# A decoder block on eight cores: ten warm-up matmuls replaced by plain fp32 matmuls of three widths

## What was changed

Two helpers stay as they are (the token turns and the bank they use). Of the loop's 24 matmuls 14 are left; behind the 12th come fourteen matmuls in plain fp32 on the same zeros: two with all 128 columns of the array, four with 64 and eight with 32. The second token turn now stands behind these.

```diff
-            for n in range(WARM_UP):
+            def plain_warm_up():
+                zero = b_hi[:, 0:4, :].bitcast(F32)
+                for tile in (P, P // 2, P // 4):
+                    for _ in range(2):
+                        for at in range(0, P, tile):
+                            nc.tensor.matmul(sum_ps[at:at + tile, 0:N], zero[:, 0, at:at + tile], zero,
+                                             start=True, stop=True)
+
+            for n in range(WARM_UP - 10):
                 last = nc.tensor.matmul(sum_ps[:, 0:N], b_hi[:, 0, :], b_hi[:, 0:4, :], start=True, stop=True)
                 if n == 6:
                     turn_tokens(0)
-                if n == 16:
+                if n == 11:
+                    plain_warm_up()
                     turn_tokens(1)
             last.then_inc(warmed_up, 1)
```

## What the kernel has to compute

```python
h = rms_norm(x, g_mix[l])
proj = jnp.einsum('bsd,dn->bsn', h, w_in[l])
cb, cc, cx, q, k, v, gate_c, gate_a = jnp.split(proj, SPLIT_POINTS, axis=-1)
conv_y = cb * causal_depthwise_conv(cc * cx, conv_w[l])
...
merged = jax.nn.sigmoid(gate_c) * conv_out + jax.nn.sigmoid(gate_a) * attn_out
x = x + jnp.einsum('bsd,de->bse', merged, w_o[l])
h = rms_norm(x, g_ffn[l])
gu = jnp.einsum('bsd,df->bsf', h, w_gate_up[l])
g_act, up = gu[..., :D_FF], gu[..., D_FF:]
x = x + jnp.einsum('bsf,fd->bsd', jax.nn.silu(g_act) * up, w_down[l])
return rms_norm(x, g_final)
```

## Where the time went without the edit

| | before |
|---|---|
| time, median of 2 runs | 268.74 us (268.58 to 268.9) |
| time of the profiled execution | 268.62 us |
| its span, slowest core (core 6) | 266.8 us |
| spans of cores 0 to 3, mean granted clock | 246.1 to 247.1 us, 0.992 to 0.999 |
| spans of cores 4 to 7, mean granted clock | 266.0 to 266.8 us, 0.885 to 0.886 |
| TensorE busy on core 6 | 259.2 us (97%) |
| VectorE, ScalarE busy on core 6 | 212.4 us (80%), 184.6 us (69%) |
| the 24 warm-up matmuls on core 6, busy | 8.1 us |

### One profiled run, no edit

The page is one execution under the profiler, slowest core; times in us unless marked ns, Lnnn a source line. Parts: engine busy times, 40 slices in busy tenths (PEclk is TensorE's granted clock), DMA queues, the critical chain, the costliest instruction groups (busy, mean ns, idle before and its releaser), DMA issues.

```text
span 266.8 us, 3444 instructions; the slowest of 8 cores (246.1 to 266.8 us)
## 1 busy us (share of the span) xinstructions
PE 259.2 (97%) x1320; PEld 208.8 (78%) x1320; DVE 212.4 (80%) x202; ACT 184.6 (69%) x201; POOL 5.9 (2%) x22
## 2 busy tenths in 40 slices
PE   7999999999999999999999999999999999999990
PEld 5888888887777777778888887888888888888880
DVE  2797399265899999965899685999899969839774
ACT  4885694657999986646865665797887668166923
POOL 0000400220000000000000000000000000000000
PEclk9998888888888888888888888889999999999999
DMA  7999999999999997698899999999999999994002
GB/s 157 325 328 335 343 337 344 349 339 330 313 340 334 350 284 249 210 290 243 262 322 348 323 327 294 283 303 322 359 334 334 340 348 351 339 322 159 0 0 79
DMA packets 12975, 77.02 MB, mean 289 GB/s; under 512 B 1568, under 2 KB 1824, under 8 KB 4256
## 3 DMA queue, kind: packets, MB, share of 16 engines
q1 hardware_dynamic: 12672, 76.48, 87.3%
q10 hardware_dynamic: 288, 0.34, 0.4%
HBM read 76.28 MB, written 0.52 MB: 288 GB/s over the span
## 4 chain that ended last, share of the span: by engine, by line
PE 96%; DVE 1%; ACT 0%; issue 0%; DVEq 0%
PE proj_ps L373 51%; PE sum_ps L393 11%; PE wide_ps L373 10%; PE turn_ps L431 5%; PE wide_ps L393 4%; PE sum_ps L445 3%; PE wide_ps L540 2%; PE sum_ps L560 2%; PE sum_ps L461 2%; PE sum_ps L480 1%; PE sum_ps L477 1%; PE sum_ps L482 1%; PE turn_ps L461 1%; PE wide_ps L461 1%; DVE x L1295 0%
## 5 line engine op out<-in xcount | busy, mean ns | idle before, releaser
L983 DVE TENSOR_TENSOR w_lo<-w_raw,w_hi 128x2048 fp32r<-128x2048 f32 (+2 forms) x74 | 156.1, 2145 | 17.7 <-ACT w_hi L717 8.3
L717 ACT ACTIVATE w_hi<-w_raw 128x2048 fp32r<-128x2048 f32 (+1 forms) x72 | 128.7, 1841 | 10.1 <-issue 10.1
L373 PE MATMUL proj_ps<-w_hi,a_hi 128*128 128x512 f32 x160 | 49.6, 437 | 0.0
L373 PE MATMUL proj_ps<-w_hi,a_lo 128*128 128x512 f32 x160 | 47.7, 424 | 0.0
L373 PE MATMUL proj_ps<-w_lo,a_hi 128*128 128x512 f32 x160 | 47.5, 423 | 0.0
L373 PEld LDWEIGHTS proj_ps<-w_lo,a_hi 128*128 128x128 f32 x160 | 33.8, 211 | 6.9
L373 PEld LDWEIGHTS proj_ps<-w_hi,a_lo 128*128 128x128 f32 x160 | 33.7, 211 | 7.0
L373 PEld LDWEIGHTS proj_ps<-w_hi,a_hi 128*128 128x128 f32 x160 | 32.3, 213 | 7.6 <-issue 1.8
L393 PE MATMUL sum_ps<-w_hi,b_hi 128*128 128x512 f32 x44 | 17.2, 391 | 0.0
L393 PE MATMUL sum_ps<-w_hi,b_lo 128*128 128x512 f32 x44 | 17.1, 389 | 0.0
L393 PE MATMUL sum_ps<-w_lo,b_hi 128*128 128x512 f32 x44 | 12.3, 389 | 0.0
(11 more groups left out here) (166 smaller groups left out, 294.3 us busy)
## 6 DMA issues: line engine op xcount, KB each, us to landing
w_raw<-in_w_stream SPq DMA_DIRECT2D x68, 1024.0 KB, 11.8
w_raw<-in_w_stream SPq DMA_DIRECT2D x12, 256.0 KB, 7.5
h_f<-in_xt_own SPq DMA_DIRECT2D x2, 256.0 KB, 4.8
hp_f<-in_xt_prev SPq DMA_DIRECT2D x2, 256.0 KB, 7.3
u_t<-in_g_final SPq DMA_DIRECT2D x1, 512.0 KB, 13.3
out_tokens<-x SPq DMA_DIRECT2D x1, 256.0 KB, 2.2
out_tokens<-x ACTq DMA_DIRECT2D x1, 256.0 KB, 2.8
masks<-in_masks SPq DMA_DIRECT2D x1, 128.0 KB, 30.5
```

The source lines that it names most:

```text
L373: last = nc.tensor.matmul(out, st[:, k, :], weights[meets_low][:, cols(k)], start=(k == 0 and j == 0), stop=(k == KT - 1 and j == len(pass ...
L717: nc.scalar.activation(w_hi[i % HI_SLOTS][:, part], w_raw[i % RAW_SLOTS][:, part], ACT.Copy).then_inc(w_hi_ready, step)
L983: V.tensor_tensor(lo, raw, hi.bitcast(F32), ALU.subtract).then_inc(w_lo_ready, end - first)
```

## A guess before measuring

TensorE was taken to bound the cores that end last, warm-up at the head of their chain. Plain matmuls +5.1 us, ten removed -2.4 us, net +2.7 us, less 0.2 us slack: 271.2 us, range 269.0 to 274.0.

## Timing with the edit

Faster: a run takes 6.2% less time than it did.

In the first comparison the changed kernel took 251.92 us (median of 9 executions, 251.39 to 272.05) and the kernel before 268.77 us (median of 8, 268.41 to 268.95). The ratio is 0.9377, 95% interval 0.9354 to 0.9401: faster by 6.2%. All 8 executions of the kernel before are, by their times, ones in which the TensorE clock of some cores fell (the profiled one of 268.62 us shows it), and the ratio leaves out the one execution of the changed kernel (272.05 us, cores 6 and 7 at a mean clock of 0.886 and 0.885) in which it fell too. A fall, in what follows, is a stretch in which a core's granted clock is 0.81.

The account below looks back on a forecast made before the run.

Parts of the forecast that it names:

- whatever lengthens the warm-up moves everything behind it: Head of the TensorE chain: the first real matmul starts at 10.32 us, right behind the last warm-up matmul.
- long split: At the first real matmul, 10.32 us: its weights and tokens were claimed ready well before, so only the warm-up delays it.
- +5.1 us for the plain matmuls: Added to the warm-up: fourteen plain fp32 matmuls on 512 columns, counted as six sets of 0.86 us.
- -2.4 us for the ten: Taken from the warm-up: ten matmuls of 128x512 removed, some 2.4 us saved.
- net +2.7 us: Whole warm-up: plain matmuls added less the ten removed, before 0.2 us was taken off.
- 2.5 us for ten with the turn behind them: Warm-up after its first seven matmuls: ten were read as about 2.5 us start to start, token turn included.
- slack of 0.2 us: Taken off the net delay of +2.7 us.
- The price of fp32: From halo matmuls on 128 columns: 0.21 us for a set of four side by side, 0.86 us for 512 columns.
- narrow pieces of one set run side by side: In the plain fp32 warm-up: overlapping pieces give 5.1 us; without overlap 12 us and 278 us in all.
- fall during the narrow matmuls: Slow-side case in the added warm-up: a clock falling during narrow matmuls would cost some 3 us more.
- Zeros ahead of the same dense work should neither prevent it nor start it earlier: Long middle stretch: the granted clock of 0.81 was expected the same after, only shifted by the delay.
- The strongest way to the other side: Altered ramp keeps the second die at full clock like the first: about 251 us; faster by over 2% had 0.13.

## Looking back

### Why the prediction was wrong

**The main cause of the outcome** is the number of executions in which TensorE's granted clock fell to 0.81, for some 160 us and on two cores or more. In the measured comparison it fell, by the times, in 8 of 8 executions of the kernel before and in 1 of 9 of the changed one, and each such fall costs about 20 us (the cores of the kernel before that fell had spans of 266.0 to 266.8 us, the others 246.1 to 247.1 us). The ratio of 0.9377 is a kernel with the fall over one without it. With the clock whole in both, the change makes the kernel slower: in a later batch of executions, beside executions of the kernel before at 248.71 and 249.26 us, its undisturbed executions had a median of 251.77 us, which is 251.77 / 248.99 = 1.011; and three kernels whose warm-up was lengthened by about the same stretch measured 1.009 to 1.012, no interval reaching 1.

**What bounds the kernel.** The prediction said TensorE to the end on the cores that end last, from a chain that was 96% TensorE, so that whatever lengthens the warm-up moves everything behind it. That was right, and at full clock too: on core 0, whose clock is whole in both kernels, the first real matmul came 3.42 us later and the last matmul 3.40 us later. Among the cores of the first die the delay at the first real matmul was between 2.15 and 3.42 us, and the median span of that die grew by 2.3 us. One reading reaches less far than it seems: the weights "long split" are those of the first real matmul alone. With the ten taken away and nothing in their place, TensorE started its real work at 7.83 us on one core and had to wait 0.68 us for the next rounded weights, until 9.38 us. For a change that starts the real work later this didn't matter.

**The sum.** Predicted were +5.1 us for the plain matmuls, -2.4 us for the ten, net +2.7 us and after slack +2.5 us. On core 6 the plain ones took 5.53 us and the ten had taken 2.24 us (the warm-up matmuls between the two turns of the tokens took 2.68 us and now 1.59 us, those behind the second turn 1.69 us and now 0.54 us), net +3.3 us; a first turn 0.2 us earlier left 3.1 us. The "2.5 us for ten with the turn behind them" was a misreading: the trace of the kernel before has 3.04 us with the turn (5.59 to 8.63 us) and 2.68 us without it. The slack of 0.2 us had no row behind it. The price of fp32, worked out from plain fp32 matmuls of 128 columns four side by side, was 8% low (5.1 for 5.5 us). That narrow pieces of one set run side by side was right: six sets took the time of six. The clock didn't fall during the narrow matmuls either: it was 1.00 on core 6 from 8 to 12 us. In executions with a fall the changed kernel took 271.26 to 272.70 us, and the kernel before 268.10 to 270.64 us in the same two batches; by the medians the changed kernel was longer by 3.6 us in one and by 3.2 us in the other. The prediction, 271.2 us, had the right sign and about two thirds to four fifths of that size.

**The step that failed.** "Zeros ahead of the same dense work should neither prevent it nor start it earlier": it was taken that the clock of 0.81 belongs to the kernel's load and stays. It belongs to an event of chance, whose odds differ by kernel and from one batch of executions to the next: the same unchanged kernel fell in 8 of 8, 2 of 13, 6 of 7 and 19 of 21 executions in four batches. The strongest way to the other side in the prediction, that the altered start "keeps the second die at full clock", at about 251 us, gave the time that was measured, and "faster by over 2%" had a chance of 0.13. As an account it was too strong: in one later batch the changed kernel fell in 3 of 4 executions and took 272.26 to 272.70 us, inside the predicted range, so which of the two times one comparison shows is in part luck. The first die at full clock over the same 240 us of dense work was the evidence that the fall is not a matter of the load alone, and it deserved more weight.

**What the change itself did to the odds.** The changed kernel and the kernel before ran side by side in three batches: 1 of 9 executions with a fall against 8 of 8, 3 of 4 against 6 of 7, and 2 of 6 against 19 of 21. In two of the three the share was clearly lower, in one no difference shows. So the change seems to lower the odds and does not prevent the fall. The plain fp32 and its narrow columns are not needed for that. With 24 rounded (fp32r) matmuls in their place, together as long, there was a fall in 1 of 8 executions, though 4 of these were in a batch in which the kernel before fell in only 2 of 13. With the ten taken away and nothing in their place there was no fall in 16, among them 6 in the minutes in which the kernel before fell in 19 of 21. That kernel has neither the delay (median 248.88 us and 248.74 us in two batches) nor the falls. Why the start of the kernel before makes a fall likely wasn't settled.

### What to carry to other kernels

Where the cores of one kernel show two clocks, read the page twice: once for the cores at full clock, once for the others, and ask for the time of each; the number of executions in which the clock falls may differ between two kernels, and this outweighs every term of a sum of microseconds. Before a gain is credited to a change, run the unchanged kernel again beside it, count in how many executions the clock fell, and compare the executions in which it is whole. Here that turns a gain of 6.2% into a loss of about 1%. Before a share of the chain that ended last is read, add the shares up: where they come to 44% of the span, the view has lost the chain half way, and the starts of the first and the last matmul tell more. A shorter warm-up was worth trying before a richer one.

### What the runs showed of the hardware that was not expected

- In the traces the fall is a single event with nearly one length: about 161 us at 0.81 on core 6 (16.7 to 177.5 us), about 159 us on core 5 of the same execution (17.8 to 177.3 us), and about 161 us on core 4 in another execution (16.9 to 177.6 us). It began 6.4 to 8.1 us after the first real matmul of its core, in the six fallen cores of two traces, and not during the 8 to 9 us of zeros before it. That is in line with the Trainium skill, "TensorE: Matmul & The Clock Gate", section "Part 1: The HAM clock gate", by which all-zero operands don't trip the limiter; two traces don't prove it.
- Not every fall has that length. In an execution of 270.90 us cores 4 and 5 had a mean clock of 0.981 and 0.980 and cores 6 and 7 of 0.870 and 0.869. Against the 0.995 of a core at full clock that is, as an estimate, some 20 us and some 180 us at 0.81. In one of 283.71 us cores 2 and 3 had 0.815 and 0.813, that is, nearly all of their span, and cores 0 and 1 had 0.891. A second fall in one execution would explain both; no trace of them was kept.
- A fall costs less than its clock. Twelve matmuls of 128x512 take 3.15 us at 0.81 and 2.73 us at 1.00, 15% more, where the clock alone would give 23%. Why wasn't tested.
- It takes cores by twos. Executions had cores 4 and 5 alone, 6 and 7 alone, all of die 1, all of die 0 (the one of 283.71 us), cores 2 to 5 across the two dies (269.83 us, clocks 0.881 to 0.883), and cores 2 to 7.
- Eight cores of dense matmuls ran for 240 us without any fall in all 16 executions of the kernel with fourteen rounded warm-up matmuls. The load alone does not bring it about.
- Two halves or four quarters of the array side by side take about as long as one plain fp32 matmul of whole width: 5.53 us for six sets of whole, half and quarter width, 5.29 us (7.93 to 13.22 us) for six of quarters, and 5.15 us (7.38 to 12.53 us) for six of whole width. The 28 records of the first are 0.59 us long each, but overlap.
